# Releasing expert weight buffers in smaller pieces, another load order for one pair, and a row-wise last down product

### What does this kernel compute?

```python
def grouped_moe(x, router_w, router_b, w_gate, w_up, w_down):
    ...
    gates = jnp.einsum('tk,tke->te', wts, jax.nn.one_hot(idx, N_EXPERTS, dtype=jnp.float32)).astype(x.dtype)
    y = jnp.zeros_like(xt)
    for e in range(N_EXPERTS):        # 16 experts, 1024 -> 512 -> 1024, float32
        hdn = jax.nn.silu(xt @ w_gate[e]) * (xt @ w_up[e])
        y = y + gates[:, e:e + 1] * (hdn @ w_down[e])
    return y.reshape(b, s, d)

def reference(...):
    for layer in range(DEPTH):
        ...
        y = grouped_moe(h, router_w, router_b, moe_w_gate[layer], moe_w_up[layer], moe_w_down[layer])
        h = layer_norm(DEEPNORM_ALPHA * h + y, ln_g[layer, 2], ln_b[layer, 2])
    return h
```

### What was edited?

Gate weights of even pairs are loaded in four pieces, each after the quarter of the gate product that last read it; before there were two pieces, each after a half. The first half of a pair's down weights is released after the first two rows k of both column halves, and the second half at the end; before both waited for the end. For pair 4 the loads are issued as gate 4, up 3, up 4 (first expert), down 3; before up 3, gate 4, down 3, up 4. The last pair computes rows 0 and 1 of both column halves as soon as the first half of the weights has landed, then rows 2 and 3, and scatters all four parts at the end, in the order of tokens; before it waited for all weights, and scattered the first column half in the middle of the second.

```diff
@@ load_gate, load_gate_quarter
-                k = slice(KD // 2, KD) if low else slice(0, KD // 2)
+                rest = slice(KD // 4, KD // 2) if not odd else slice(0, KD // 2)
+                k = slice(rest.start + low * KD // 2, rest.stop + low * KD // 2)
...
+            def load_gate_quarter(l, p, low):
+
+                k = slice(low * KD // 2, low * KD // 2 + KD // 4)
+                for j in range(2):
+                    if first(p) and not low:
+
+                        sp.wait_ge(*at(PE, stream[first_expert_slot[l] + j - RING][1]))
+                    full = lower_quarter_full[j] if low else quarter_full[j]
+                    sp.dma_start(expert_dst(l, 0, j)[:, k, :], expert_src(l, 0, 2 * p + j)[:, k, :]).then_inc(full, 16)
@@ load_next_gate
-                sp.wait_ge(gate_halfway, p - 1 + l * PAIRS)
-                load_gate(l, p, odd, False)
-                sp.wait_ge(gate_done, turn(l, p - 2))
-                load_gate(l, p, odd, True)
+                for low, used in enumerate((gate_halfway, gate_done)):
+                    if not odd:
+                        sp.wait_ge(gate_quarter, turn(l, p - 2, 2, low))
+                        load_gate_quarter(l, p, low)
+                    sp.wait_ge(used, turn(l, p - 2))
+                    load_gate(l, p, odd, low)
@@ load_next_down
+                sp.wait_ge(down_halfway, turn(l, p - 1))
+                load_down(l, p, (0,))
                 sp.wait_ge(down_done, turn(l, p - 1, 2, 1))
-                load_down(l, p)
+                load_down(l, p, (1,))
@@ order of the loads
-                    for p in range(3, 6):
+                    load_next_gate(l, 4, False)
+                    load_next_up(l, 3)
+                    load_up_after(l, 4, False)
+                    load_next_down(l, 3)
+
+                    for p in range(4, 6):
                         odd_next = p % 2 == 0
                         load_next_up(l, p)
                         load_next_gate(l, p + 1, odd_next)
                         load_next_down(l, p)
                         load_up_after(l, p + 1, odd_next)
@@ VectorE, pair
                     for half in range(2):
                         dve.wait_ge(high_out, turn(l, p, 2, half))
                         low_part(half).then_inc(low_out, 1)
-                        if last(p):
-                            add_out(p, (2 * half, 2 * half + 1))
+                    if last(p):
+                        add_out(p, BY_TOKENS, BY_TOKENS)
@@ TensorE, pair: gate product (quarters for even pairs)
-                    gate_weights(odd, b)
-                    up_product(l, 0, odd, range(KD // 2)).then_inc(gate_halfway, 1)
...
+                    up_product(l, 0, odd, range(KD // 4)).then_inc(gate_quarter, 1)
+                    if not odd:
+                        gate_weights(odd, b)
+                    up_product(l, 0, odd, range(KD // 4, KD // 2)).then_inc(gate_halfway, 1)
@@ TensorE, last pair
+                        for half in range(2):
+                            pe.wait_ge(added, part_turn(l, p - 1, 2 + half, IN_ORDER))
+                            ins = down_product(l, half, range(2))
+                        ins.then_inc(down_halfway, 1)
                         for j in range(2):
                             pe.wait_ge(second_full[j], 16 * (p + (l * PAIRS + 1)))
-                        pe.wait_ge(added, part_turn(l, p - 1, 2, IN_ORDER))
-                        down_product(l, 0).then_inc(down_done, 1)
-                        pe.wait_ge(added, part_turn(l, p - 1, 3, IN_ORDER))
-                        down_product(l, 1, range(2))
-                        scattered(p, (0, 1))
-                        down_product(l, 1, range(2, 4)).then_inc(down_done, 1)
-                        scattered(p, (2, 3))
+                        for half in range(2):
+                            down_product(l, half, range(2, 4)).then_inc(down_done, 1)
+                        scattered(p, BY_TOKENS)
                         return
```

More of the change, by code:

```diff
@@ L516, in trunk_kernel @@
         second_full = [sem(f"second_full{j}") for j in range(2)]
+        quarter_full = [sem(f"quarter_full{j}") for j in range(2)]
+        lower_quarter_full = [sem(f"lower_quarter_full{j}") for j in range(2)]
+        gate_quarter = sem("gate_quarter")
+        down_halfway = sem("down_halfway")
         gate_halfway = sem("gate_halfway")
@@ L573, in trunk_kernel @@
         G_BANK, U_BANK, O_BANK, Y_BANK = 0, 1, 6, 4
-        IN_ORDER, UPPER_FIRST = (0, 1, 2, 3), (2, 3, 0, 1)
+        IN_ORDER, UPPER_FIRST, BY_TOKENS = (0, 1, 2, 3), (2, 3, 0, 1), (0, 2, 1, 3)
         def part_turn(l, p, i, order):
@@ L633, in load_gate @@
             def load_gate(l, p, odd, low):
-                k = slice(KD // 2, KD) if low else slice(0, KD // 2)
+                rest = slice(KD // 4, KD // 2) if not odd else slice(0, KD // 2)
+                k = slice(rest.start + low * KD // 2, rest.stop + low * KD // 2)
                 for j in range(2):
-                    if first(p) and not low:
+                    if first(p) and odd and not low:
                         sp.wait_ge(*at(PE, stream[first_expert_slot[l] + j - RING][1]))
@@ L656, in load_up, with load_down @@
                 sp.dma_start(dst[:, rows, :], expert_src(l, 1, 2 * p + j)[:, rows, :]).then_inc(full, 16)
-            def load_down(l, p):
-                for part in range(2):
+            def load_down(l, p, parts=range(2)):
+                for part in parts:
                     k = slice(2 * part, 2 * part + 2)
@@ L721, in _ @@
                     l += 1
-                    for low in (False, True):
+                    for low in range(2):
+                        load_gate_quarter(l, 0, low)
                         load_gate(l, 0, False, low)
@@ L1270, in add_out @@
                         if last(p):
-                            dve.wait_ge(added, turn(l, p, 4, i))
+                            dve.wait_ge(added, part_turn(l, p, i, order))
                             ins = V.bn_stats(lnb[:, t, half, :], hv)
@@ L1955, in pair @@
                         pe.wait_ge(gathered_dve, batch(l, b, 2, 0))
-                    gate_weights(odd, b)
-                    up_product(l, 0, odd, range(KD // 2)).then_inc(gate_halfway, 1)
+                    if not odd:
+                        for j in range(2):
+                            pe.wait_ge(quarter_full[j], 16 * (b + (l * BATCHES + 1)))
+                    else:
+                        gate_weights(odd, b)
+                    up_product(l, 0, odd, range(KD // 4)).then_inc(gate_quarter, 1)
+                    if not odd:
+                        gate_weights(odd, b)
+                    up_product(l, 0, odd, range(KD // 4, KD // 2)).then_inc(gate_halfway, 1)
                     if not odd:
@@ L1961, in pair @@
                         pe.wait_ge(gathered_dve, batch(l, b, 2, 1))
-                    gate_weights_lower(odd, b)
-                    up_product(l, 0, odd, range(KD // 2, KD)).then_inc(gate_done, 1)
+                    if not odd:
+                        for j in range(2):
+                            pe.wait_ge(lower_quarter_full[j], 16 * (b + (l * BATCHES + 1)))
+                    else:
+                        gate_weights_lower(odd, b)
+                    up_product(l, 0, odd, range(KD // 2, 3 * KD // 4)).then_inc(gate_quarter, 1)
+                    if not odd:
+                        gate_weights_lower(odd, b)
+                    up_product(l, 0, odd, range(3 * KD // 4, KD)).then_inc(gate_done, 1)
                     pe.wait_ge(*((odd_up_full, 16 * (b + (l * BATCHES + 1))) if odd else
@@ L2006, in pair @@
                             pe.wait_ge(added, part_turn(l, p - 1, 2 + half, IN_ORDER if odd else UPPER_FIRST))
-                        down_product(l, half, range(2))
+                        ins = down_product(l, half, range(2))
+                    ins.then_inc(down_halfway, 1)
                     for j in range(2):
```

### What does the profiler show before the change?

How to read it: one execution, slowest core, us unless ns; L and a number is a source line. 1 busy time by engine, 2 the same in 40 slices (tenths; PEclk the granted TensorE clock), 3 DMA queues, 4 the chain that set the end, 5 groups by cost and what they waited for, 6 DMA issues and landing times.

```text
span 1007.5 us, 13763 instructions
## 1 busy us (share of the span) xinstructions
PE 954.0 (95%) x5566; PEld 640.9 (64%) x5566; DVE 453.6 (45%) x789; ACT 273.5 (27%) x421; POOL 32.8 (3%) x51
## 2 busy tenths in 40 slices
PE   7999999999999999999997999999998999999984
PEld 6999985599956634343433799999855343434331
DVE  4775663545344333232321775775345332323225
ACT  3564337234312211111110434434302111111110
POOL 1010410000000000000000000000000000000000
PEclk9999999999999999999999999999999999999997
DMA  9955002354347499999999965408358799999991
GB/s 345 343 201 201 10 2 75 140 204 167 129 181 316 167 411 424 423 423 427 422 425 409 389 241 178 167 2 335 126 226 357 295 421 424 422 427 423 423 415 44
DMA packets 67498, 281.03 MB, mean 279 GB/s; under 512 B 6092, under 2 KB 6516, under 8 KB 42868
## 3 DMA queue, kind: packets, MB, share of 16 engines
q1 hardware_dynamic: 65200, 273.88, 68.6%
q10 hardware_dynamic: 2244, 6.38, 1.6%
HBM read 279.20 MB, written 1.05 MB: 278 GB/s over the span
## 4 chain that ended last, share of the span: by engine, by line
PE 77%; DMA 11%; DVE 5%; ACT 3%; issue 2%; SPq 1%; POOL 0%; DVEq 0%; ACTq 0%
PE ps L1779 37%; PE ps L1894 15%; DMA ring<-in_moe_w_down 11%; PE ps L1903 10%; PE ps L1785 3%; PE ps L1790 3%; PE ps L2245 2%; PE ps L2232 2%; DVE ring_low L1627 1%; PE ps L1861 1%; PE ps L1848 1%; PE ps L1849 1%; PE ps L1850 1%; DVE arena L1290 1%; SPq L667 1%
## 5 line engine op out<-in xcount | busy, mean ns | idle before, releaser
L1779 PE MATMUL ps<-split 128*128 128x256 f32 x1312 | 237.9, 284 | 0.6 <-DVE ring_low L1627 0.6
L1779 PEld LDWEIGHTS ps<-split 128*128 128x128 f32 x1312 | 203.2, 190 | 1.9 <-DVE ring_low L1627 0.9
L1894 PE MATMUL ps<-ring,hT 128*64 128x512 f32 x640 | 167.7, 593 | 0.0
L1779 PE MATMUL ps<-split,ring_low 128*128 128x256 f32 x496 | 140.4, 283 | 0.0
L1627 DVE TENSOR_TENSOR ring_low<-ring,split 128x2048 fp32r<-128x2048 f32 x45 | 103.2, 2297 | 53.8 <-ACT split L1138 53.8
L1903 PE MATMUL ps<-ring,arena 128*64 128x512 f32 x512 | 117.2, 608 | 10.7 <-DMA ring<-in_moe_w_down 9.7
L1894 PE MATMUL ps<-arena,hT 128*64 128x512 f32 x384 | 111.6, 592 | 5.2 <-issue 5.2
L1138 ACT ACTIVATE split<-ring 128x2048 fp32r<-128x2048 f32 x45 | 85.7, 1910 | 75.7 <-PE ps L1779 55.1
L1290 DVE TENSOR_TENSOR arena<-arena,ps 128x512 f32<-128x512 f32 x16 | 17.2, 1075 | 191.8 <-PE ps L1894 191.8
L1894 PEld LDWEIGHTS ps<-ring,hT 128*64 128x64 f32 x640 | 55.9, 137 | 70.3 <-issue 70.1
L1779 PEld LDWEIGHTS ps<-split,ring_low 128*128 128x128 f32 x496 | 94.6, 191 | 0.0
(11 more groups left out here) (280 smaller groups left out, 1181.1 us busy)
## 6 DMA issues: line engine op xcount, KB each, us to landing
ring<-in_moe_w_down SPq DMA_DIRECT2D x64, 1024.0 KB, 13.8
ring<-in_moe_w_up SPq DMA_DIRECT2D x48, 1024.0 KB, 15.6
ring<-in_moe_w_gate SPq DMA_DIRECT2D x32, 1024.0 KB, 10.8
arena<-in_moe_w_gate SPq DMA_DIRECT2D x32, 1024.0 KB, 16.5
ring<-in_xa_w_kv SPq DMA_DIRECT2D x8, 2048.0 KB, 8.2
arena<-in_moe_w_up SPq DMA_DIRECT2D x16, 1024.0 KB, 20.1
ring<-in_ab_w_in SPq DMA_DIRECT2D x6, 2048.0 KB, 16.2
ring<-in_sc_w_in SPq DMA_DIRECT2D x6, 2048.0 KB, 20.8
```

The source lines that it names most:

```text
L1779: ins = M(dst, a, b, start=i == 0, stop=i == len(pairs) - 1)
L1894: ins = M(b[r, :], xgT[:, k, o + j * SLOTS:o + (j + 1) * SLOTS], w[j][:, k, :], start=k == 0, stop=k == KD - 1)
```

### What were the times without the change?

| what | value |
|---|---|
| median of the runs | 1006.8 us |
| profiled execution, its own time | 1009.24 us |
| its span | 1007.5 us |
| granted TensorE clock, mean | 0.986 |
| TensorE busy | 954.0 us (95%) |
| VectorE, ScalarE busy | 453.6 us, 273.5 us |
| HBM read | 279.20 MB, 278 GB/s over the span |
| TensorE matmuls of the down product (L1903) waiting for their weights | 9.7 us in all |

### What was expected?

The weight stream was taken to bound the kernel where the change acts. Gains of 3.8 us (layer 1 last pair), 4.3 us (layer 0) and 1.4 us (earlier stream) summed to 9.5 us, hence 997.3 us, between 993 and 1003.

### Did it help?

The kernel needs nearly the same time, 0.42% less.

The changed kernel takes 1005.0 us (median of 20 runs, 999.1 to 1010.8), and the kernel before, run beside it, 1008.4 us. The ratio is 0.9958 with a 95% interval of 0.9941 to 0.9975: 4.2 us faster, with 2.5 to 5.9 us inside the interval. The forecast was 997.3 us.

What follows compares the result with a forecast made beforehand.

Steps and rivals of the forecast that it cites:

- The stream of weights bounds the expert stages, so a reordering inside it moves waits only.: Where the change acts, TensorE waits only for weight bytes, about 423 GB/s in layer 1; earlier down-weight release mostly deepens a full queue.
- The stream starts earlier and so ends earlier, 0.7 us per layer.: First reload waits for a quarter gate product, not half: 1.7 us earlier, smaller pieces may return about 1 us; 0.7 counted.
- The last pair of layer 1 gains 3.8 us.: Down rows 0 and 1 fill TensorE's 2.67 us idle wait; the last statistics end at 994.7 us instead of 998.5.
- In layer 0 it gains 4.3 us.: Same last-pair gain in layer 0: TensorE's next work begins at 553.6 us instead of 559.15, the norm moves only 3.8 us.

### Why was the prediction wrong in size?

The direction was right. The main cause of the outcome is the new last pair: with it alone, all loads as before, the kernel takes 0.9963 of the time before (0.9940 to 0.9986), as the whole change does (0.9958); with everything but it, 1.0010 (0.9987 to 1.0034). Its two parts, the row-wise product and the later scatter in token order, were not run apart; in the traces the down product begins 2.3 us sooner after the resumed up product (10.3 against 12.6 us), and the rest of the gain lies behind it. The forecast counted 9.5 us, and 4.2 us were measured; the median of 1005.0 us lies outside the range of 993 to 1003 us. The kernel before also measured 1008.4 us in the runs beside it, where the forecast started from 1006.8.

- *The stream of weights bounds the expert stages, so a reordering inside it moves waits only.* Right: with all changed loads and the old last pair nothing is gained.
- *The stream starts earlier and so ends earlier, 0.7 us per layer.* This step failed. The 0.7 us were an estimate without a row. Over the 20 expert stages of ten traces the start was about as forecast: with gate quarters the first 8 MB had landed after 26.6 us in the mean, without after 27.2. But from 20 to 140 us the stream then moved 50.5 MB in place of 50.8, which is 0.7 us of it, and the up weights of the last pair landed after 188.8 us with quarters and 188.6 without. The kernel before with these gate loads in quarters and nothing else took 1.0013 of the time (0.9988 to 1.0038), so the term was nothing, in place of 1.4 us. The packets under 8 KB went from 42868 to 51573. The Trainium skill, "DMA: Bandwidth & Descriptors", section "Bandwidth", advises DMAs of at least 1 MiB; the change halves pieces of that size, and the 0.6% fewer bytes from 20 to 140 us agree in direction. That the piece size is the cause, and not the separate releases, was not isolated.
- *The last pair of layer 1 gains 3.8 us.* This term was mis-sized. The up product of the last pair waits for its weights in both orders; from its restart to the last statistics the traces show 27.5 us before, 24.15 us for the new order at full clock and 25.85 us in the changed kernel's own layer 1: a gain of 3.35 or 1.65 us. The forecast took TensorE's arrival at the down product as fixed. But the 2.6 us wait for the down weights, which the new order fills, had also absorbed delays: with the old order a low clock in the up product still ends at 26.3 us, less than a usual 27.5, as the wait shrinks (to 1.07 us). With the new order nothing absorbs it, and its 1.7 us (8.78 against 7.09) are paid in full. Besides, the rows that the forecast used held 1.4 us of low clock in the down product (6.74 us for 24 matmuls; 5.3 at full clock), and it counted the new order at full clock throughout.
- *In layer 0 it gains 4.3 us.* Right in this trace, with luck: from the resumed up product at 534.09 us before and 532.36 after, the next projection began after 25.1 and 20.4 us, 4.6 us less, and the rest of the layer carried it on. The low clock happened to miss this last pair. With the new last pair alone it fell there, and the same stretch took 21.9 us, 3.2 us less than before.
- *Not foreseen:* in layer 1 of this trace up 7 (the first half of the last pair's up weights) landed 190.5 us after the first gate product, against 188.0 before, though the stream had moved 78.1 MB by then (410 GB/s), against 77.3 (411 GB/s). So some 0.8 MB of later pieces had overtaken it. The lag arose early: TensorE was already 2.5 us behind at the last pair's gate product, and two landings of the first 35 us came 4.6 and 4.0 us after the one ahead of them, where 1 MB otherwise takes about 2.5 us. The end of that stream, 970 to 981 us in slices of 0.275 us, points to one slow member:

```profile
GB/s 447 387 417 417 477 447 447 357 417 447 417 417 417 417 417 447 328 328 328 328 238 268 179 89 30 30 30 30 30 30 30 30 0 0 0 0 0 0 0 0
```

About 30 GB/s is one of 16 engines at a stream of 424 to 447 GB/s, and for the last 2.2 us nothing else moves. By the Trainium skill, "DMA: Bandwidth & Descriptors", section "Why a DMA increments its semaphore by 16 and not by 1", a load counts as landed only when all its engines are done; the late landing beside more bytes moved agrees. It is not a fixed cost of the changed loads: with them and the old last pair up 7 landed after 187.6 us in layer 1. In 20 stages the landing lay between 187.6 and 190.5 us. This is the latest; the next, 189.8 us, is in a kernel with the loads of before, and the two have the thinnest tails of layer 1 (27 and 52 GB/s in the last 3 us, where the others have 109 or more).

So the sum of 9.5 us loses 1.4 us for the stream, and 0.5 to 2.2 us in the last pair of layer 1. That leaves 6 to 7.6 us by the traces, against 4.2 us (2.5 to 5.9) in the runs. The two spans that the traces compare differ by 5.3 us, but at mean clocks of 0.986 and 0.988. Over all 181 runs the clock varies from 0.978 to 0.993, and 0.001 goes with 0.79 us; without the 1.6 us of those 0.002, 3.7 us remain, close to the runs. That the clock is part of the shortfall is argued and not shown: the forecast took the low clock of the down product as gone for good, some 1.4 us in each layer, yet the changed kernel got no better clock in its runs (0.9857) than before (0.9855), although the last pair lost its wait. To test it, five matmuls with unused results were put into the idle waits, on alternating halves of the array. They removed no time in the kernel before (1.0031, and the low clock came in the up product of both layers) nor with the new last pair (0.9957), but both kernels gained an idle stretch of about 2 us behind layer 0's experts, so this settles nothing. Where the rest stays is not shown.

### What carries over to other kernels?

A wait that a change fills may have been a cushion. Price the new order with the low-clock stretches and late landings that the old wait had hidden, or count only what is left when they come. In a saturated stream of loads, a quicker release is worth at most the time by which the stream restarts earlier, and only if the smaller pieces run as fast for the rest of the way; here they gave 0.6 us back at the start and lost it later. Begin a product on the part of its operands that has landed, and put the chain behind it in the order in which its readers need it: the two together were the whole gain.

### What did the runs show of the hardware?

TensorE's low-clock stretches in the last pairs cost 1.4 to 1.7 us each, and the clock goes with much of the spread between executions: the changed kernel took 999.1 us at a mean clock of 0.990 and 1010.8 us at 0.980. In the last pairs they followed an idle wait of 2.5 to 2.7 us in some cases and not in others, with the same instructions: in one trace of the changed kernel the up product behind that wait ran at the full clock in layer 0 and partly at the low one in layer 1. Two matmuls on different halves of the array overlap and two on the same half do not: the five extra matmuls (ten records in the trace) took 4.5 us on one half, and 2.7 us on alternating halves. In all four kernels with extra matmuls TensorE idled 1.7 to 2.4 us in the first projection behind layer 0's experts, for nothing that the profile shows, where before had 0.25 us at that place. The first half of the last pair's up weights landed 187.6 to 190.5 us after a layer's first gate product in the 20 stages traced, so a single trace of such a stream cannot show a shift of 1 us.
